# Output projection, first residual, dense feed-forward and second residual of a diffusion block in one program block

**Trace summary.** One profiled execution on the slowest core, in us unless ns is written; L12 is line 12 of the kernel. 1 busy time (PEld: TensorE's weight loads), 2 busy tenths in 40 slices (PEclk: granted clock), 3 DMA queues, 4 the chain that ended last, 5 costly groups with the idle time before them and its releaser, 6 DMA issues. The chain is left out here.

```text
span 10785.5 us, 136580 instructions
## 1 busy us (share of the span) xinstructions
PE 9635.5 (89%) x51264; PEld 6613.1 (61%) x51265; DVE 2756.5 (26%) x5614; ACT 1840.5 (17%) x3638; POOL 334.6 (3%) x436
## 2 busy tenths in 40 slices
PE   9973999949999996663999999999999999999993
PEld 3452677524444443222878878878878788788782
DVE  1146455232222223532111111111111111111112
ACT  1123233120000001222111111111111111111112
POOL 0010000020000000101000000000000000000002
PEclk9975999969999998885999999999999999999996
DMA  5312000163000002338331111112221121211224
GB/s 199 114 46 74 3 5 5 61 243 136 18 18 23 18 18 92 113 122 281 106 110 59 58 65 48 57 67 71 70 76 58 64 73 58 74 59 58 80 93 156
DMA packets 516428, 849.04 MB, mean 79 GB/s; under 512 B 25428, under 2 KB 386692, under 8 KB 508446
## 3 DMA queue, kind: packets, MB, share of 16 engines
q1 hardware_dynamic: 472196, 677.08, 18.6%
q0 software_dynamic: 44064, 169.59, 4.2%
HBM read 639.13 MB, written 207.46 MB: 78 GB/s over the span
## 5 line engine op out<-in xcount | busy, mean ns | idle before, releaser
L2791 PEld LDWEIGHTS ex_psH<-ex_xt,ex_w 128*128 128x128 f32 x32256 | 3690.0, 193 | 400.9 <-issue 400.9
L2791 PE MATMUL ex_psH<-ex_xt,ex_w 128*128 x32256 | 3713.4, 276 | 120.5 <-issue 77.0
L2801 PE MATMUL ex_psY<-ex_w,ex_a 128*128 128x512 f32 x4032 | 1814.5, 593 | 6.1 <-DVE ex_a L2855 6.1
L2855 DVE TENSOR_TENSOR ex_a<-ex_s,ex_psH 128x128 f32<-128x128 f32 x1008 | 289.8, 288 | 4565.5 <-PE ex_psY L2801 3231.1
L2801 PEld LDWEIGHTS ex_psY<-ex_w,ex_a 128*128 128x128 f32 x4032 | 727.6, 190 | 730.7 <-issue 730.7
L2845 ACT ACTIVATE ex_s<-ex_psH 128x128 f32<-128x128 f32 x1008 | 279.3, 277 | 4483.6 <-PE ex_psH L2791 4483.6
L870 PE MATMUL fd_psU<-fd_ht,fd_w 128*128 128x512 f32 x1408 | 620.5, 593 | 65.8 <-DMA fd_w<-in_e_w 65.8
L2845 ACT ACT_TABLE_LOAD x504 | 646.6, 1283 | 94.4 <-DVE ex_a L2855 14.2
L870 PE MATMUL fd_psG<-fd_ht,fd_w 128*128 128x512 f32 x1408 | 618.6, 592 | 0.0
L881 PE MATMUL fd_psY<-fd_w,fd_a 128*128 128x512 f32 x1408 | 615.0, 592 | 0.0
L2865 DVE TENSOR_TENSOR ex_ya<-ex_psY,ex_ya 128x512 f32 x936 | 603.4, 686 | 25.4 <-PE ex_psY L2801 25.4
(11 more groups left out here) (336 smaller groups left out, 5322.6 us busy)
## 6 DMA issues: line engine op xcount, KB each, us to landing
ex_w<-in_o_w SPq DMA_DIRECT2D x336, 1024.0 KB, 7.7
en_ch<-in_w_mod SPq DMA_DIRECT2D x48, 1024.0 KB, 5.0
fd_w<-in_e_w SPq DMA_DIRECT2D x66, 512.0 KB, 5.3
xs<-fd_zero POOLq DMA_DIRECT2D x44, 512.0 KB, 55.6
ys<-fd_zero POOLq DMA_DIRECT2D x44, 512.0 KB, 56.4
tr_x<-xs SPq DMA_DIRECT2D x44, 512.0 KB, 4.9
xst<-tr_ht SPq DMA_DIRECT2D x44, 512.0 KB, 4.9
ex_xt<-xst POOLq DMA_DIRECT2D x36, 512.0 KB, 7.0
```

Source lines behind the costliest of these rows:

```text
L2791: last = nc.tensor.matmul(psH[:, h, q * P:(q + 1) * P], W[:, s, k, h * P:(h + 1) * P], XT[:, k, bass.ds(at, P)], start=k == 0, stop=k == K ...
L2801: last = nc.tensor.matmul(psY[:, c], A[:, h], W2[:, s, h, c * BANK:(c + 1) * BANK], start=h == 0, stop=h == HU - 1)
L2855: nc.vector.tensor_tensor(A[:, h], S[:, h], psH[:, h, P:2 * P], ALU.mult).then_inc(a_done, 1)
```

**Old kernel.**

| | us |
|---|---|
| median of 3 executions | 10770.32 (10770.31 to 10776.65) |
| the profiled execution, own time | 10786.95 |
| its span in the profile | 10785.5 |

**Task.**

```python
y = mix @ w_o                                          # 2048 x 1024 @ 1024 x 1024
x = x + ga_m[:, None, :] * rmsnorm(y, g_mix_post[0])
hx = modulate(rmsnorm(x, g_ffn_pre[0]), sh_f, sc_f)    # h * (1 + scale) + shift
def swiglu(h, w1, w3, w2):
    return (jax.nn.silu(h @ w1) * (h @ w3)) @ w2       # D_FF = 2816
x = x + ga_f[:, None, :] * rmsnorm(swiglu(hx, e_w1, e_w3, e_w2), g_ffn_post[0])
hx = modulate(rmsnorm(x, g_mix_pre[1]), sh_m, sc_m)    # enters the second layer's 2-D DFT
```

**Patch.** One program, `dense`, takes the place of the four. Each row tile of `mix` is transposed and projected; its PSUM banks are read directly by the norm and the residual; the normalized rows are transposed by TensorE behind the next tile's projection and written, modulated, into the SBUF tile `HT`, from which the feed-forward reads. `y` and `hT` no longer go through HBM; the sum `x1` is still stored, and loaded again for the second residual. The feed-forward adds up in `HX` itself, whose space holds `w_o` and the small tiles of the first part until then. The first addition of a chunk is a copy, so nothing is set to zero ahead. The second residual of a block of 512 tokens is done, for three of the four blocks, between the blocks of the last chunk, and for the fourth behind it. The first two chunks of weights are loaded before the projection's third tile of `mix`, and the clearing of `xs` and `ys` begins with the program. Loops are unrolled.

The diff, cut (the bodies of the four functions before are above; semaphore lists and the parts that repeat their pattern are left out):

```diff
+def dense(nc, mix_d, w_o, x0_d, gate0, cols, w1, w3, w2, gate1, mrow_d, x1_d, x2_d, ident_d, HX, clear):
...
+        YA = HX
+        WO = HX[:, 0:KD]
+        MIX = [HX[:, 8 + s] for s in range(2)]
+        HM = [HX[:, 10 + s].rearrange("p (k n) -> p k n", k=KD) for s in range(2)]
+        X0 = [HX[:, 12 + s] for s in range(2)]
+        XN = [HX[:, 14 + s] for s in range(2)]
+        junk = W1[:, 0].rearrange("p k n -> p (k n)")
+        SH = W3[:, 0].rearrange("p k n -> p (k n)")
+        SC = W2[:, 0]
...
+            def load_mix(n):
+                if n >= 2:
+                    sp.wait_ge(mt_done, n - 1)
+                sp.dma_start(MIX[n % 2], rows(mix_d, n)).then_inc(mix_in[n % 2], 16)
+
+            def load_x0(n):
+                if n >= 2:
+                    sp.wait_ge(x1_stored[n % 2], 16 * (n // 2))
+                    sp.wait_ge(normed0, n - 1)
+                sp.dma_start(X0[n % 2], rows(x0_d, n)).then_inc(x0_in[n % 2], 16)
+
+            w1v = w1.rearrange("a (k p) (f n) -> (a f) p k n", p=P, n=P)
+            w3v = w3.rearrange("a (k p) (f n) -> (a f) p k n", p=P, n=P)
+            w2v = w2.rearrange("a (f p) n -> (a f) p n", p=P)
+
+            def load_w(c):
+                if c >= 2:
+                    sp.wait_ge(y_done, (c - 1) * NB * per)
+                sp.dma_start(W1[:, c % 2], w1v[c]).then_inc(w_in[c % 2], 16)
+                sp.dma_start(W3[:, c % 2], w3v[c]).then_inc(w_in[c % 2], 16)
+                sp.dma_start(W2[:, c % 2], w2v[c]).then_inc(w_in[c % 2], 16)
+
+            sp.dma_start(ident[:, :], ident_d).then_inc(const_in, 16)
+            load_mix(0)
+            wov = w_o.rearrange("(k p) n -> p k n", p=P)
+            for h in range(2):
+                sp.dma_start(WO[:, :, h * BANK:(h + 1) * BANK], wov[:, :, h * BANK:(h + 1) * BANK]).then_inc(wo_in, 16)
+            sp.dma_start(G[:, :], gate0.rearrange("(a n) -> a n", a=1).to_broadcast([P, D])).then_inc(const_in, 16)
+            sp.dma_start(mod[:, :, :], cols).then_inc(const_in, 16)
+            load_x0(0)
+            load_mix(1)
+            load_x0(1)
+            load_w(0)
+            load_w(1)
+            for n in range(NT):
+                if n + 2 < NT:
+                    load_mix(n + 2)
+                sp.wait_ge(summed0, n + 1)
+                sp.dma_start(rows(x1_d, n), X0[n % 2]).then_inc(x1_stored[n % 2], 16)
+                if 1 <= n and n + 1 < NT:
+                    load_x0(n + 1)
+            sp.wait_ge(scaled0, NT)
+            sp.dma_start(G[:, :], gate1.rearrange("(a n) -> a n", a=1).to_broadcast([P, D])).then_inc(g1_in, 16)
+            for c in range(2, FC):
+                load_w(c)
...
+            def load_x1(t):
+                if t >= RING:
+                    sp.wait_ge(x2_stored[t % RING], 16 * (t // RING))
+                    sp.wait_ge(normed, t - RING + 1)
+                sp.dma_start(RX[:, t % RING], rows(x1_d, t)).then_inc(x1_in[t % RING], 16)
+            for t in range(RING):
+                load_x1(t)
+            sp.wait_ge(y_done, (FC - 1) * NB * per)
+            sp.dma_start(SH, mrow_d[0:1].to_broadcast([P, D])).then_inc(mr_in, 16)
+            sp.dma_start(SC, mrow_d[1:2].to_broadcast([P, D])).then_inc(mr_in, 16)
+            for t in range(NT):
+                sp.wait_ge(summed, t + 1)
+                sp.dma_start(rows(x2_d, t), RX[:, t % RING]).then_inc(x2_stored[t % RING], 16)
+                if t >= 1 and t + RING - 1 < NT:
+                    load_x1(t + RING - 1)
...
+            def project_mix(n):
+                pe.wait_ge(hm_a, n + 1)
+                pe.wait_ge(hm_v, n + 1)
+                if n >= 2:
+                    pe.wait_ge(scaled0, n - 1)
+                for h in range(2):
+                    if n == 0:
+                        pe.wait_ge(wo_in, 32)
+                    for k in range(KD):
+                        last = nc.tensor.matmul(PS[:, o_bank(n) + h], HM[n % 2][:, k], WO[:, k, h * BANK:(h + 1) * BANK],
+                                                start=k == 0, stop=k == KD - 1)
+                last.then_inc(o_done, 1)
...
+            def turn_x(n):
+                pe.wait_ge(normed0, n + 1)
+                if n:
+                    pe.wait_ge(ht_a, n)
+                    pe.wait_ge(ht_v, n)
+                for k in range(KD):
+                    last = nc.tensor.transpose(PS[:, 2 + k // 4, k % 4 * P:(k % 4 + 1) * P], XN[n % 2][:, k * P:(k + 1) * P], ident[:, :])
+                last.then_inc(xt_done, 1)
...
+            def down(n):
+                c, b = n // NB, n % NB
+                pe.wait_ge(a_done, n + 1)
+                for j in range(per):
+                    i = n * per + j
+                    if i >= 4:
+                        pe.wait_ge(y_added, i - 3)
+                    elif i < 2:
+                        pe.wait_ge(scaled0, NT)
+                    else:
+                        pe.wait_ge(ht_a, NT)
+                        pe.wait_ge(ht_v, NT)
+                    t, h = j // 2, j % 2
+                    nc.tensor.matmul(PS[:, y_bank(i)], A[:, b % 2, t * P:(t + 1) * P], W2[:, c % 2, h * BANK:(h + 1) * BANK],
+                                     start=True, stop=True).then_inc(y_done, 1)
+
+            turn_mix(0)
+            for n in range(NT):
+                if n + 1 < NT:
+                    turn_mix(n + 1)
+                project_mix(n)
+                if n:
+                    turn_x(n - 1)
+            pe.wait_ge(scaled0, NT - 1)
+            up(0)
+            turn_x(NT - 1)
+            pe.wait_ge(scaled0, NT)
+            for n in range(1, N):
+                up(n)
+                down(n - 1)
+            down(N - 1)
...
+            def norm_y(t):
+                act.wait_ge(y_added, (N - NB) * per + (t + 1) * 2)
+                if t:
+                    act.wait_ge(sq_y, t)
+                    act.wait_ge(sq_x, max(0, t - 1 - t % 2))
+                else:
+                    act.wait_ge(y_done, (FC - 1) * NB * per)
+                nc.scalar.activation(junk, YA[:, t], ACT.Square, accum_out=stat[:, 1, 0, t:t + 1]).then_inc(sq_y, 1)
+                act.wait_ge(sq_y, t + 1)
+                nc.scalar.activation(stat[:, 1, 1, t:t + 1], stat[:, 1, 0, t:t + 1], ACT.Sqrt, bias=eps[:, 0:1], scale=1.0 / D).then_inc(root_y, 1)
+
+            def norm_x(t):
+                act.wait_ge(summed, t + 1)
+                nc.scalar.activation(junk, RX[:, t % RING], ACT.Square, accum_out=stat[:, 1, 3, t:t + 1]).then_inc(sq_x, 1)
+                act.wait_ge(sq_x, t + 1)
+                nc.scalar.activation(stat[:, 1, 4, t:t + 1], stat[:, 1, 3, t:t + 1], ACT.Sqrt, bias=eps[:, 0:1], scale=1.0 / D).then_inc(root_x, 1)
+
+            def settle(b):
+                for t in range(b * TB, (b + 1) * TB, 2):
+                    norm_y(t)
+                    norm_y(t + 1)
+                    norm_x(t)
+                    norm_x(t + 1)
+
...
+            for n in range(N):
+                silu(n)
+                if n > N - NB:
+                    settle(n - (N - NB) - 1)
+            settle(NB - 1)
...
+            def hidden(n):
+                dve.wait_ge(silu_done, n + 1)
+                if n >= 2:
+                    dve.wait_ge(y_done, (n - 1) * per)
+                nc.vector.tensor_tensor(A[:, n % 2], S[:, n % 2], PS[:, 4 + n % 2], ALU.mult).then_inc(a_done, 1)
+
+            def add(n):
+                c, b = n // NB, n % NB
+                for j in range(per):
+                    i = n * per + j
+                    t, h = b * TB + j // 2, j % 2
+                    out = YA[:, t, h * BANK:(h + 1) * BANK]
+                    dve.wait_ge(y_done, i + 1)
+                    if c == 0:
+                        if t in (12, 13):
+                            dve.wait_ge(x1_stored[t % 2], 16 * (NT // 2))
+                        nc.vector.tensor_copy(out, PS[:, y_bank(i)]).then_inc(y_added, 1)
+                    else:
+                        nc.vector.tensor_tensor(out, PS[:, y_bank(i)], out, ALU.add).then_inc(y_added, 1)
+
+            def add_x(t):
+                dve.wait_ge(root_y, t + 1)
+                nc.vector.reciprocal(stat[:, 1, 2, t:t + 1], stat[:, 1, 1, t:t + 1]).then_inc(inv_y, 1)
+                dve.wait_ge(inv_y, t + 1)
+                nc.vector.scalar_tensor_tensor(YA[:, t], YA[:, t], stat[:, 1, 2, t:t + 1], G[:, :], ALU.mult, ALU.mult).then_inc(scaled, 1)
+                dve.wait_ge(scaled, t + 1)
+                dve.wait_ge(x1_in[t % RING], 16 * (t // RING + 1))
+                nc.vector.tensor_tensor(RX[:, t % RING], RX[:, t % RING], YA[:, t], ALU.add).then_inc(summed, 1)
+
+            def norm_x(t):
+                dve.wait_ge(root_x, t + 1)
+                nc.vector.reciprocal(stat[:, 1, 5, t:t + 1], stat[:, 1, 4, t:t + 1]).then_inc(inv_x, 1)
+                dve.wait_ge(inv_x, t + 1)
+                nc.vector.scalar_tensor_tensor(YA[:, t], RX[:, t % RING], stat[:, 1, 5, t:t + 1], SC, ALU.mult, ALU.mult).then_inc(normed, 1)
+
```

(229 more changed lines are left out.)

360 lines of the change are left out of this document (6 added, 354 removed).

**Effect.** Faster: a run takes 1.5% less time than it did.

The changed kernel takes 10617.19 us (median of 4, 10611.17 to 10622.71) against 10773.49 us before (median of 4, 10770.31 to 10777.50): a ratio of 0.9854, 95% interval 0.984 to 0.9869, or 156 us less. The prediction said 10560 us, 10505 to 10620. The time lies in the range, 57 us above its middle.

A forecast was written before the change was run, and what follows sets the result against it. The prediction took TensorE to bound the kernel while matmuls run, and hand-overs between programs otherwise. Gains of 159 - 45 + 84, about 200 us, taken as 210, gave 10560 us, range 10505 to 10620.

The forecast's parts named there:

- The residual hidden under the projection: Projection: eight more transposes per tile cost about 17 us in all, 176 us come back, net gain about 159 us.
- The collision with the clears: Projection's start: TensorE starts about 20 us later and stands about 25 us before the third mix tile, 45 us lost.
- The settle under the last chunk: Feed-forward's last chunk: twelve of sixteen tiles settle there, VectorE overruns TensorE by about 9 us in three blocks, 27 us.
- the long durations: Settle on VectorE: two operations of 3.1 and 1.4 us, with 1.2 us for the sum, about 6 us per tile.
- The tail: Behind the feed-forward: the last block's four tiles, folds and barriers leave about 50 us of the 161.
- The last step, from the sum to the number: Whole kernel: the summed gain of about 200 us was taken as 210 us, since part of the collision may hide.
- The way to a slower kernel: Clears and narrow weight loads starve every mix tile, settle stalls each last-chunk block: about 10800 us; chance of slower 0.01.

**Why the time fell by 156 us, and where the prediction was off.**

**The main cause.** Four programs that handed their rows to each other through HBM, each behind a barrier, became one in which TensorE has products to do while the norms and the residual run. Between the attention and the second layer the traces show 163.3 us less. From the first transpose of `mix` to the first product of the feed-forward it took 414.7 us and takes 291.9 us; the residual's own pass, in which TensorE waited 78.6 us for rows and ran its transposes at half the clock for 31.5 us, is gone, and so is the 65.8 us wait for rows and weights from HBM. From the last product of the feed-forward to the first of the second layer it took 160.9 us and takes 56.7 us. Against these gains stand 20.0 us more at the start (38.2 for 18.2) and 43.7 us more in the feed-forward (1858.5 for 1814.8).

**The residual hidden under the projection: right.** The prediction let eight more transposes cost about 1 us per tile and 17 us in all. Undisturbed, a tile came every 15.48 us in the changed kernel and every 14.61 us before: 0.87 us each, 14 us in all. The first residual's work on VectorE and ScalarE never held TensorE up.

**The collision with the clears: the mechanism right, one of its two sizes too small.** The clears are the 46 MB of zeros that GpSimd's queue writes over two scratch tensors. The prediction expected a start 20 us later and a stall of 25 us before the third tile. Measured were 20.0 us and 39.2 us, 35.0 of them in that one stall. With the clears held back until the projection was done, the kernel took 10560.0 us, 57 us less; with the clears in place and only the weight loads moved behind most of the `mix` tiles, it took 10578.1 us, 39 us less. So 17.5 of the 20.0 us at the start are the clears' (with them held back TensorE waited 20.7 us there, against 38.2 us with them and 18.2 us before the change), and the stall is lost to clears and weight loads together: SyncE's queue was held by the weight issues until 38.4 us after the first transpose, and in those 57 us the clears had 18.26 MB through the DMA engines and everything else 5.21 MB. In the stretch from which the prediction took its rows, the feed-forward's start before the change, the shares were about even, 11.79 and 10.00 MB, as 8.4 of those 10.00 MB came in rows of 8 KB. Counted in packets the two queues were about even both times: 3229 and 3442 before, 5014 and 5014 after, where 4096 of SyncE's packets were rows of 512 bytes. That a stall as long would not come with wider rows is an inference from these counts; no run changed the rows. That the clears' queue and SyncE's queue take turns on each DMA engine is what the Trainium skill states on its page "DMA: Bandwidth & Descriptors", section "Queues, rings and completion order": an engine goes round the queues that have work, a packet from each at a time. The uneven bytes agree with it, since a turn with rows of 512 bytes carries less than one with rows of 4 KB.

**The settle under the last chunk: the step that failed most.** The prediction charged three overruns of 9 us, 27 us; the feed-forward got 43.7 us longer. The waits were 7.45, 7.34 and 20.5 us. The first two are near the estimate. The third is not like them: behind the third settled block TensorE has no next block of products to start, only the last multiplication, whose additions stand behind all the four tiles of the settle in VectorE's order. A block of products takes 13.7 us, and the third wait is 13.1 us longer than the second. The rest, 8 us, is the clock, which the prediction left out: the granted clock was at its lower level (half rate, 1.2 GHz) for 44 of the 72 us from its first fall, in the first wait, to the end of the last product, and eight matmuls behind that wait took 6.67 us, where eight of the same take 3.60 us. The mean over the last 100 us was 0.78. With the whole settle put behind the chunk, the feed-forward took 1813.8 us at the full clock and the gap behind it 130.8 us, and the kernel was 34.7 us slower: the interleaving pays, but only by 29 us in the traces and 35 us in the times, less than half of the 74.1 us that it takes from the gap.

**Why a settled block is that long.** While GpSimd adds the shift (2.3 us), an operation of VectorE that runs alone in 1.28 us takes 3.15 to 3.40 us. With GpSimd's sixteen additions left out, those operations took 1.285 us, TensorE's waits for additions fell from 35.3 to 18.6 us and the kernel took 28.4 us less. The prediction had the long durations in its sum. The Trainium skill, page "SBUF — State Buffer", section "SBUF: two separate sides", calls the pair of ports that the two engines share an exclusive lock: who comes second is blocked for the whole of the other's instruction. The trace agrees: a VectorE operation begun 0.16 us after GpSimd's addition ended 1.08 us behind the addition's end, 3.28 us in all.

**The tail, from the feed-forward's last product to the second layer's first: 50 us forecast, 56.7 us measured.** The difference is GpSimd's drain at the block's end, 7.24 us after a program in which its queue had issued the clears and 0.04 us at the end of the settle program before. In the kernel before, the same drain stood at the end of the feed-forward's program and was over long before anything asked for it. With one more drain right behind the last clear, under the projection, the 7.24 us fell there, and the tail took 49.5 us; the times of that kernel, 3.8 us lower, do not resolve it by themselves.

**The last step, from the sum to the number, went the wrong way.** The sum was about 200 us, and the prediction raised it to 210 because part of the collision might hide. None did: in the trace the start came out as estimated, the stall, the last chunk and the tail above their estimates, and 163 us were left (200 less 14 for the collision, 17 for the last chunk and 7 for the tail, and 3 more from the cheaper transposes, to within 2 us). Nearly every miss had the same sign. That the time still lies in the range, 3 us inside its upper end and with one of the four executions above it, is owed to the width of the range as much as to the sum. The way to a slower kernel that the prediction named, clears that starve every tile of `mix`, did not come: with the clears in place and the weights queued behind most of the tiles TensorE waited 7.2 us for tiles, in six waits.

**What is not the change's own.** The collision was there before as well: in the kernel before, with the clears held back, TensorE waited 38.4 us for its first weights instead of 65.8 us, and the kernel took 10746.5 us for 10777.9 us. Fusing with late clears in both kernels is worth 186 us; the change as made gives 30 of them back, as the clears cost 57 us in the changed kernel and 31 us in the kernel before. What remains open is the split of the 186 us between one program for all and the traffic through HBM that it removes; no run here parts them.

**What to carry to other kernels.**

A bulk transfer that nothing waits for belongs where the critical loads are few: here 46 MB of zeros cost 57 us at the head of a program and nothing under the feed-forward (1857.1 us with them, 1858.5 us without). When loads must run beside such a transfer, put what is needed next ahead of what is needed later, here the tiles of `mix` ahead of the weights (39 us). Before work is laid under the last matmuls, count what TensorE still has to run beside each piece; the last piece has no cover, and after a stall the products themselves ran at the lower clock at first, here at twice their time.

**What the runs showed of the hardware that was not expected.**

- GpSimd's drain takes 7.24 us at the end of a program in which its queue issued 88 DMAs, whether they landed 2 ms before it (the changed kernel) or 0.4 us before it (the early drain), with additions ahead of it or without; once taken, the next one is short (0.03 us, and the wait at the block's end fell from 12.1 to 4.9 us). In the kernel before it took 7.40 us after a program in which the queue issued 32 loads, and 0.03 and 0.04 us at the end of the projection's and the settle's programs, where it issued none.
- The DMA engines moved about as much in both stretches of collision (400 GB/s before the change, 412 GB/s after), and both times about as many packets for each of the two queues (3229 and 3442, then 5014 and 5014). The bytes that the critical queue got fell from 10.00 of 21.8 MB to 5.21 of 23.5 MB.
- Each of the 20 and 23 barriers behind a program cost about 0.35 us of waiting (7.1 and 7.9 us), so their number matters at each end of a program.
